# Programs of ScalarE and VectorE in another order, y steps one a block, and the first tap of the width-3 convolution on ScalarE

**Trace summary.** The page is one execution under the profiler, slowest core; times in us unless marked ns, Lnnn a source line. Parts: engine busy times, 40 slices in busy tenths (PEclk is TensorE's granted clock), DMA queues, the critical chain, the costliest instruction groups (busy, mean ns, idle before and its releaser), DMA issues.

```text
span 4728.9 us, 67279 instructions; the slowest of 8 cores (4693.4 to 4728.9 us)
## 1 busy us (share of the span) xinstructions
PE 3842.3 (81%) x22818; PEld 1787.8 (38%) x22818; DVE 3064.2 (65%) x4184; ACT 801.7 (17%) x1308; POOL 406.7 (9%) x772
## 2 busy tenths in 40 slices
PE   0139999999999899888867777889998798888882
PEld 0124444444444444444333333334443343333330
DVE  1452222688889988867766666788887566564454
ACT  1101111222111111111121121111111132221110
POOL 1111111000000000000100000000000000000000
PEclk9869999999999999999988888999999899999996
DMA  9799998676678777777766776766665799989998
GB/s 192 153 162 183 182 183 173 139 157 147 151 167 172 160 147 167 130 147 151 147 137 141 140 149 131 148 126 132 134 132 118 186 210 217 223 204 230 225 218 284
DMA packets 310161, 791.47 MB, mean 167 GB/s; under 512 B 35776, under 2 KB 85056, under 8 KB 309824
## 3 DMA queue, kind: packets, MB, share of 16 engines
q0 software_dynamic: 110592, 402.70, 52.0%
q1 hardware_dynamic: 174464, 359.30, 25.4%
q10 hardware_dynamic: 24768, 25.17, 1.8%
HBM read 1022.73 MB, written 166.99 MB: 252 GB/s over the span
## 4 chain that ended last, share of the span: by engine, by line
PE 35%; DMA 28%; DVE 16%; issue 12%; another core or an unknown queue 2%; ACT 2%; SPq 1%; DVEq 1%; ACTq 0%; POOL 0%; POOLq 0%
PE psY L441 19%; PE psZ L441 9%; DMA yu<-v_d 6%; PE psX L441 5%; DMA yu<-w_ada 5%; DMA yu<-zr_d 4%; DMA aq<-w_ada 4%; DVE acc L843 2%; DMA pl_d<-aq 2%; DMA ops<-pl_d 2%; DMA outT<-yu 1%; DVE wq L1120 1%; PE psS L431 1%; DVE tt L1112 1%
## 5 line engine op out<-in xcount | busy, mean ns | idle before, releaser
L441 PE MATMUL psY<-ops,wq 128*128 128x512 bf16 x6912 | 1575.2, 385 | 125.5 <-ACT ob L696 48.4
L441 PEld LDWEIGHTS psY<-ops,wq 128*128 128x128 bf16 x6912 | 682.3, 99 | 977.9 <-issue 193.1
L441 PE MATMUL psY<-ops,tt 128*128 128x512 bf16 x2304 | 598.5, 419 | 269.7 <-ACT ob L662 269.7
L843 DVE SCALAR_TENSOR_TENSOR acc<-ub,c_wB,acc 128x512 f32<-128x512 f32 (+1 forms) x928 | 628.0, 746 | 0.2 <-issue 0.2
L441 PE MATMUL psZ<-ops,tt 128*128 128x512 bf16 x2304 | 529.1, 383 | 33.3 <-DVE ops L1279 24.3
L441 PE MATMUL psZ<-ops,wq 128*128 128x512 bf16 x2304 | 529.6, 384 | 30.1 <-DVE ops L1211 18.5
L441 PE MATMUL psX<-ops,wq 128*128 128x512 bf16 x2304 | 533.8, 386 | 0.0
L1317 POOL DMA_DIRECT2D wq<-w_in x448 | 237.4, 530 | 2763.8 <-PE psZ L441 1266.9
L441 PEld LDWEIGHTS psY<-ops,tt 128*128 128x128 bf16 x2304 | 238.4, 106 | 597.6 <-issue 387.9
L441 PEld LDWEIGHTS psZ<-ops,tt 128*128 128x128 bf16 x2304 | 226.8, 99 | 314.0 <-issue 49.3
L441 PEld LDWEIGHTS psZ<-ops,wq 128*128 128x128 bf16 x2304 | 227.1, 99 | 310.9 <-issue 46.6
(11 more groups left out here) (167 smaller groups left out, 2650.6 us busy)
## 6 DMA issues: line engine op xcount, KB each, us to landing
wq<-w_in POOLq DMA_DIRECT2D x448, 512.0 KB, 7.4
wq<-w_out POOLq DMA_DIRECT2D x128, 512.0 KB, 13.8
yu<-w_ada POOLq DMA_DIRECT2D x102, 512.0 KB, 18.9
aq<-w_ada POOLq DMA_DIRECT2D x90, 512.0 KB, 9.5
raw_d<-ob SPq DMA_DIRECT2D x32, 1024.0 KB, 13.4
yu<-xT SPq DMA_DIRECT2D x64, 512.0 KB, 6.7
yu<-raw_d SPq DMA_DIRECT2D x118, 256.0 KB, 7.5
ops<-pl_d ACTq DMA_DIRECT2D x12, 2048.0 KB, 21.4
```

Source lines behind the costliest of these rows:

```text
L441: ins = e.matmul(out[:, 0:H], lhsT=weights[j], rhs=op(j, r), start=(start and j == 0), stop=(stop and j == KP - 1), skip_group_check=True)
L843: ins = e.scalar_tensor_tensor(out=out, in0=src, scalar=tap(k), in1=out, op0=ALU.mult, op1=ALU.add)
```

**Starting point.**

| | before |
|---|---|
| time, median of 3 | 4763.5 us |
| time of the profiled execution | 4730.44 us |
| its span, slowest core | 4728.9 us |
| spans of the 8 cores | 4693.4 to 4728.9 us |
| PE (TensorE) busy | 3842.3 us, 81% |
| DVE (VectorE) busy | 3064.2 us, 65% |
| ACT (ScalarE) busy | 801.7 us, 17% |
| granted TensorE clock, mean of the core | 0.924 |
| read from HBM | 1022.73 MB |

**Reference program.**

```python
h = _rmsnorm(x, norm_g[l]) * (1.0 + scale[:, None, :]) + shift[:, None, :]
proj = jnp.einsum("bsd,de->bse", h, w_in[l])
a_b, a_c, a_x, a_z, b_v, b_g, b_z = jnp.split(proj, SPLITS, axis=-1)
y_a = a_b * _causal_depthwise_conv(a_c * a_x, conv_a_w[l]) * jax.nn.silu(a_z)   # width 3
u = b_v * jax.nn.sigmoid(b_g)
u = _causal_depthwise_conv(u, conv_b_w[l]) + conv_b_b[l]                        # width 31
y_b = jax.nn.silu(_layernorm(u, ln_b_g[l], ln_b_b[l])) * jax.nn.silu(b_z)
y = jnp.concatenate([y_a, y_b], axis=-1)
x = x + gate[:, None, :] * jnp.einsum("bse,ed->bsd", y, w_out[l])
# after the layer: return _rmsnorm(x, final_g)
```

**Patch.** The order of blocks in the first two stages is new: of the zz blocks of p = 0, those of index 9 and up now follow their cx block and are finished in place (no y step), and 50 y steps are left in the second stage instead of 64, one a block, in two alternating sets of buffers. The late steps get four sets and the final scaling five (before: three each). On ScalarE the activations that finish a block move from its end to behind the next block's second eviction, and y steps sit between the third and fourth evictions. On VectorE the finishing work of a block moves behind taps, the taps have four positions a block instead of three, and the sum of squares works in place on the convolution's result. The first tap of the width-3 convolution, a multiplication by a column of weights, moves from VectorE to ScalarE.

```diff
...
+    fixed = []
     for k in range(CA // 2):
-        pairs0 += [block("cx", 0, 2 * k), block("cx", 0, 2 * k + 1)]
-        if k + 1 < CA // 2:
-            pairs0.append(block("bz", 0, k + 1))
-    mix0 = spread(0, [block("zz", 0, c) for c in range(CA)] + [block("bz", 0, 0)], pairs0, NWIN - CA - 1)
...
-    for grp in groups:
-        while c < CA and c * nv // CA <= len(mix1):
-            mix1.append(block("vg", 1, c))
-            c += 1
-        mix1 += grp
-    assert len(mix1) == NWIN
+        fixed += [block("zz", 0, k), block("bz", 0, k)]
+    fixed.append(block("zz", 0, CA // 2))
+    groups0 = [[block("cx", 0, k)] + ([block("zz", 0, k)] if k >= RZ else []) for k in range(CA)]
+    groups1 = [[block("cx", 1, k), block("zz", 1, k)]
+               + ([block("bz", 1, k - 3)] if 3 <= k < 3 + CA // 2 else []) for k in range(CA)]
+    mix0 = fixed + mixed(0, groups0, NWIN - len(fixed), 0)
+    mix1 = mixed(1, groups1, NWIN - NWIN // 14 - 6, 4)
...
-    job_start = [S0 + n * (2 * NWIN - S0) // NJ for n in range(NJ + 1)]
+    S1 = phase_start[1] + NWIN // 7
...
+    job_first, job_done = {}, {}
+    for half, (lo, hi) in enumerate(((S0, S1), (S1, 2 * NWIN))):
+        shut = ((phase_start[1] - 1, 3), (phase_start[1], 0), (2 * NWIN - 1, 3))
+        wins = [(b, k) for b in range(lo, hi) for k in range(4) if (b, k) not in shut]
...
+                n, k = half * CA + t // NOPS, t % NOPS
+                taps[key].append((n, k))
...
+        for hf in range(2):
+            todo.append((at[("zz", 1, j)] + 1, "ya", j, hf))
...
-            todo.append(("ya", 0, j, hf, at[("zz", 1, j)] + 1))
-            todo.append(("yb", 0, j, hf, LN[0] + 3))
-    end = 2 * NWIN - 2
-    for b in range(NWIN + 1, end + 1):
-        late = len(todo) > end + 1 - b
-        for pos in (1, 3):
-            ready = [t for t in todo if t[4] <= b]
-            if ready and (pos == 1 or late):
-                t = min(ready, key=lambda t: (t[4], t[0]))
-                todo.remove(t)
-                steps.append(t[:4] + ((b, pos), ((b, 2) if pos == 1 else (b + 1, 0)), 0))
-    assert not todo and steps[-1][5] <= (end + 1, 0)
-    NYM = len(steps)
-    for k in range(2 * CA):
-        b, pos = LN[1] + 3 + k // 3, k % 3
-        steps.append(("yb", 1, k // 2, k % 2, (b, pos), (b, pos + 1), k % 3))
...
+    for b in range(NWIN + 2, 2 * NWIN - 2):
+        ready = [t for t in todo if t[0] <= b]
+        if ready:
+            t = min(ready)
+            todo.remove(t)
+            steps.append(t[1:] + (b,))
+    assert not todo
...
+    lates = [(j, hf) for hf in (1, 0) for j in range(CA)]
+    NL = len(lates)
+    late_at = {}
+    for m in range(NL):
+        late_at[(LN[1] + 3 + m // 3, m % 3)] = m
...
-        ysl = [(yunit(4), yunit(5)), (yunit(6), yunit(7)), (vs[:, 0:H], vs[:, H:T])]
...
+        ysl = [(yunit(4), yunit(5)), (yunit(6), yunit(7))]
+        hh_f = bass.AP(hh, 0, [[KC * (HALO + 2), 128], [1, 2 * H]]).bitcast(F32)
+        lsl = ysl + [(vs[:, 0:H], vs[:, H:T]), (sq[:], hh_f)]
+        zb = [yunit(0, 2), yunit(2, 2), yunit(6, 2), vs[:], aq[:].bitcast(F32)]
...
-
-            if n < NYM:
-                return yunit(6).bitcast(BF16)[:, 0:H]
...
+        def y_out(n):
+
+            return ysl[n % 2][1].bitcast(BF16)[:, 0:H]
...
+            def silu_gate(n):
+
+                kind, j, hf, _ = steps[n]
+                z = ysl[n % 2][1]
                 w = 2 * j if kind == "ya" else 2 * CA + j
-                e.wait_ge(*loaded(n))
-                e.wait_ge(v_sb, small[at[("zz", 1, j) if kind == "ya" else shift_of_bz(j // 2)]] + 1)
-                e.activation(out=ysl[0][1], in_=ysl[0][1], func=AF.Silu, bias=shw[:, w:w + 1]).then_inc(a_sl, 1)
-
...
+            def late_silu(b):
+
+                s = b % 2
+                kind, p, i, w = blocks[b]
+                if kind == "cx":
+                    e.wait_ge(v_cp, n_co[b])
+                    e.activation(out=tile1(s), in_=pair(s, "12", 1), func=AF.Copy,
+                                 scale=cn["wA"][:, i * CONV_A:i * CONV_A + 1]).then_inc(a_cx, 1)
+                if kind == "vg":
+                    e.wait_ge(v_c22, b + 1)
...
+                if b > 0:
+                    late_silu(b - 1)
+
                 e.wait_ge(p_slot, 7 * b + 3)
                 e.activation(out=quad(s, "12"), in_=psY[s][:], func=AF.Copy).then_inc(a_y1, 1)
                 handover(b, 2)
...
+                if b - 1 in step_at:
+                    n = step_at[b - 1]
+                    if steps[n][0] == "yb":
+                        silu_ln(steps[n][1], ysl[n % 2][0], n + 1)
+                late_ln(b, 0)
+                late_ln(b, 1)
...
+                if b in done_job:
+                    csquare(done_job[b])
+                if b in step_at:
+                    silu_gate(step_at[b])
+
                 e.wait_ge(p_slot, 7 * b + 5)
                 if b > 0:
...
-                silus(b, 2)
                 hsquare(b, 1)
+                late_ln(b, 2)
...
+            def gated(b):
...
+                step(e.tensor_copy(out=column(s, -1), in_=cxc[:, i, :]))
+                e.wait_ge(v_s, own[0])
+                e.tensor_tensor(out=tile2(s), in0=tile1(s), in1=tile2(s), op=ALU.mult).then_inc(v_cp, 1)
...
                 if kind == "cx":
...
-                    step(e.tensor_scalar(out=tile1(s), in0=pair(s, "12", 1), scalar1=wa[0], scalar2=None,
-                                         op0=ALU.mult))
-                    step(e.tensor_copy(out=cxc[:, i, :], in_=column(s, H - 1)))
-                    after()
+                    e.wait_ge(a_cx, n_co[b])
                     for dst, src in ((quad(s, "11"), quad(s, "22", 1)), (quad(s, "21"), quad(s, "12"))):
...
+            def norm(vt, hf, p):
+                e.wait_ge(v_lr, 2 * (p + 1))
+                step(e.tensor_tensor(out=vt, in0=vt, in1=lnr[hf], op=ALU.mult))
+                after()
+                e.tensor_tensor(out=vt, in0=vt, in1=lnm[hf], op=ALU.add).then_inc(v_ya, 1)
+
+            def y_begin(n):
+
+                kind, j, hf, _ = steps[n]
+                x, z = ysl[n % 2]
+                e.wait_ge(*step_loaded(n))
+                if kind == "ya":
+                    e.wait_ge(a_sl, n + 1)
+                    e.wait_ge(*bias_ready("zz", j))
+                    e.scalar_tensor_tensor(out=x, in0=x, scalar=shw[:, 2 * j + 1:2 * j + 2], in1=z, op0=ALU.add,
+                                           op1=ALU.mult).then_inc(v_ya, 1)
+                else:
+                    norm(x, hf, 0)
+
+            def y_end(n):
+
+                x, z = ysl[n % 2]
+                if steps[n][0] == "ya":
+                    e.wait_ge(v_ya, n + 1)
+                    e.wait_ge(*co_loaded(n))
+                else:
+                    e.wait_ge(a_ls, n_yb[n])
+                    e.wait_ge(a_sl, n + 1)
+                e.tensor_tensor(out=y_out(n), in0=x, in1=z, op=ALU.mult).then_inc(v_y, 1)
+
...
+                conv_taps(b, 1)
+                if b > 0 and blocks[b - 1][0] != "out":
+                    post(b - 1)
...
+                late_end(b, 0)
+                late_end(b, 1)
+                late_begin(b, 2)
+                conv_taps(b, 2)
...
                 e.wait_ge(p_slot, 7 * b + 6)
                 e.wait_ge(a_y0, b + 1)
                 add(quad(s, "11"), psX[:], b, 0).then_inc(v_c11, 1)
-                ysteps(b, 3)
-                hsteps(b, 3)
-                hfinish(b, 3)
-                fins(b, 3)
-                if b == phase_start[3] + 1:
-                    zfinish(0, 1)
-                if b == phase_start[3] + 1:
-                    e.wait_ge(a_rz, 1)
-                    step(e.reciprocal(out=rz, in_=rz))
...
+                    e.wait_ge(*step_stored(n - 2))
+                sem_l = step_loaded(n)[0]
...
+                    stored(at[("zz", 0, j)])
+                    e.dma_start(out=z, in_=raw_d[j][:, 0, cols]).then_inc(sem_l, 16)
+                    e.dma_start(out=x, in_=raw_d[j][:, 1, cols]).then_inc(sem_l, 16)
...
+            def load_co(n):
+
+                kind, j, hf, _ = steps[n]
+                if kind == "ya":
+                    stored(at[("cx", 0, j)])
+                    e.wait_ge(v_ya, n + 1)
+                    e.dma_start(out=ysl[n % 2][1], in_=co_d[j][:, hf * H:(hf + 1) * H]).then_inc(co_loaded(n)[0], 16)
...
-                if b > 0:
-                    store_block(b - 1)
...
+                if b - 2 in step_at:
+                    store_step(step_at[b - 2])
+                if b - 1 in step_at:
+                    load_co(step_at[b - 1])
+                raw = b > 0 and blocks[b - 1][0] in ("zz", "bz") and b - 1 not in n_zz and b - 1 not in n_bz
+                if raw:
+                    store_block(b - 1)
+                if b in step_at:
+                    load_step(step_at[b])
+                if b > 0 and not raw:
+                    store_block(b - 1)
...
```

(195 more changed lines are left out.)

563 lines of the change are left out of this document (251 added, 312 removed).

**After the run.** The kernel now needs 9.5% less time.

The changed kernel took 4303.7 us (median of 4 executions), the kernel before 4760.9 us on the same chip: a ratio of 0.905 (95% interval 0.901 to 0.909), so 9.5% faster. The profiled execution of the changed kernel has a span of 4305.3 us on its slowest core, against 4728.9 us before: 423.6 us less. These medians are over all four executions each; ratios and all later comparisons leave out executions in which one die ran at a lower clock (fast ones alone: 4300.4 against 4758.3 us), and where that leaves one execution, no interval is given.

What follows compares the result with a forecast made beforehand. The prediction took TensorE to bound the kernel where the change acts, held up by its evictions. It summed 228 + 57 - 30 = 255 us off 4763 us to about 4510 us, range 4390 to 4670 us.

Steps and rivals of the forecast that it cites:

- waits for the three evictions of psY: TensorE's waits at L662, L696 and L710, 351 us over the span; 65% were to go, 228 us.
- Slow matmuls behind the waits: TensorE's matmuls after 47 waits cost up to 47 x 1.9 = 89 us; 65%, about 57 us, were to go.
- 30 us taken off for new waits: Allowance against the gain: VectorE's order has less slack in the first stage, and the convolution's first sixteen jobs are packed closer.
- The 442 of 500 us that the worry rested on: VectorE's busy time in the first stage, given as the reason to expect new waits there.
- The first tap and the vanished steps: The first tap leaves VectorE and some y steps vanish; said to lie off the path, with no gain counted.
- The finishing activations out of the next eviction's way: On ScalarE, a block's finishing activations move clear of the next block's first eviction; a helper without its own size.
- The rival, VectorE as the bound of both input stages (4880 us): 112 blocks each grow by 1.5 us, costing 168 us, with few waits recovered: about 4880 us; chance of slower 0.05.

**Why the time fell further than predicted.**

The main cause, shown: the y steps' loads stood in ScalarE's in-order program where TensorE needed the eviction behind them. With these loads left out of the kernel before (each step's activation then waits for the step before it instead, and all stays in its place), the second stage fell from 1804.5 to 1610.2 us and the kernel from 4760.9 to 4550.1 us. The other way round, with the loads of the changed kernel merely issued about 12 us later in a block, its second stage grew from 1489.9 to 2021.2 us and the kernel from 4303.7 to 4853.4 us, with 50 waits of 9.6 us for 50 steps. That explains 194 of the 315 us of the second stage. Another 40 us came back when the taps, the finishing activations and VectorE's product of a zz block with its convolution all went to their old places; 80 us of the stage, and the 109 us of the other stages, are measured but not traced to a part of the change.

The prediction was 4510 us (4390 to 4670), a gain of 255 us; measured were 4303.7 us and a gain of 457 us, 423.6 us by the profiled spans (the profiled execution of the kernel before was 30 us below its median). The direction was right, and so was the mechanism for the second stage; the time lies below the range. The sum of 255 us is 168.6 us short of the 423.6. Term by term:

- **The prediction expected 65% of the waits for the three evictions of psY to go, 228 of 351 us.** Measured: 350.6 to 88.8 us, so 262 us, 75%. That the total comes so near is luck, as two misses cancel. In the second stage nearly all went, 253.6 to 2.7 us, since one step a block with loads issued half a block ahead leaves none late; in the first, 37.3 us (an eviction at L696) fell to 3.1. But in the last two stages they rose from 59.6 to 83.1 us, where the prediction let more sets of buffers for late and final steps have the same effect. There ScalarE's first eviction now waits for the store of the block two before it to leave `ob` (40.2 and 83.2 us on ScalarE, before 15.3 and 9.4 us), with the DMA engines busy for 0.95 and 0.92 of the time. The two stages still got 25.3 and 21.1 us shorter, by other waits that went.
- **Slow matmuls behind the waits: 57 us, 65% of 47 x 1.9.** Measured: TensorE's busy time fell by 97.8 us. The price of one wait was about right (69 us in the second stage, where such waits fell from 38 to 3, is 2.0 us for each), but the 47 are the waits for one eviction, of 69 for all three, and 65% was too low a share.
- **Other waits of TensorE: not in the sum at all.** It also waited for VectorE's weight differences, for its sums over the activations at a stage's turn, and for psZ's eviction: 107.8 us in seven rows, of which 30.9 us for weight differences in the fourth stage; after the change 29.4 us. That is 78 us, less 16 us by which the wait for w_ada into `aq` grew (36.0 to 51.9 us), as TensorE now runs up against that load. The 62 us left are the largest single miss: the prediction summed the rows of one buffer and put all others at nothing, without a reason. Which part of the change removed them no run isolates.
- **30 us taken off for new waits, above all on VectorE in the first stage.** None came there: TensorE waited for VectorE's results in it for 6.0 us, at its start. The front and first stage together got 62.6 us shorter (49 us in the run with the loads issued later, which has the same program up to there), with VectorE busy for 1051.7 of the first stage's 1495.4 us. The 442 of 500 us that the worry rested on is high use, but not lateness: with the taps dealt out as before, the changed kernel's second stage grew by only 9 us. New waits came in the fourth stage instead, behind the stores named above.
- The four misses are 34, 41, 62 and 30 us, 167 of the 168.6 us that the sum was short.
- **The first tap and the vanished steps lie off the path.** For the tap this is borne out: with it back on VectorE the second stage took 5.9 us longer of 1489.9. The vanished steps were not tested.
- **The finishing activations out of the next eviction's way.** The prediction counted them among the helpers. Put back alone they cost 2.5 us in the second stage, which is less than executions of one program differ by. With them, the zz product and the taps all as before, the stage took 40 us longer.
- **The rival, VectorE as the bound of both input stages (4880 us),** did not come; VectorE's busy time in them rose from 66% to 70% and from 74% to 86% of a shorter stage, but TensorE waited for its sums only where a stage begins (6.0 us in the first, 7.2 us in the second).

**What to carry to other kernels.**

In an in-order engine that also evicts for TensorE, work out for each wait the time at which the next eviction is needed, and issue its load so that it ends before that; the length of the wait by itself does not tell its cost (5.47 us cost nothing, 15.09 us cost 6.88 and slow matmuls besides). When such waits go, add up the slow matmuls behind them and look at all of TensorE's waits, not only those booked on one buffer. And estimate stage by stage: one flat share hid that waits vanished in the second stage and grew in the last two, where evictions came to wait for the stores of earlier blocks. Of three old places in VectorE's and ScalarE's programs, two cost under 10 us in the second stage when put back alone, all three together 40 us; whether it takes all three was not tested.

**What the runs showed of the hardware.**

The price of an idle TensorE in the matmuls after it was larger than expected. Sixteen of them (128x128 by 128x512) take 3.62 us undisturbed. In the kernel before without its loads, they took 3.61 us after a wait of 0.93 us, 6.35 us after 10.01 us, and 6.06, 5.83, 5.72 and 5.66 us after four waits of 5.65 us. In the changed kernel, waits of 2.53, 2.83 and 3.18 us with sixteen one-column matmuls between were followed by 5.02, 5.30 and 6.07 us, one of 2.44 us by 3.61 us. Waits that cost nothing alone can cost when two stand close together: in the kernel without loads a wait of 1.23 us was followed by 3.61 us, as was the one of 0.93 us, but the two below, of 1.27 and 0.96 us, by 5.30 us:

```profile
2409.65 0.54 PE L412 MATMUL psS<-cact_b,aq 128*128 128x1 bf16 x16 [1.27 <-DMA aq<-w_ada]
2411.15 5.30 PE L441 MATMUL psY<-ops,tt 128*128 128x512 bf16 x16 [0.96 <-ACT ob L662]
2416.28 3.62 PE L441 MATMUL psZ<-ops,wq 128*128 128x512 bf16 x16
```

So idle stretches of equal length cost unequally (5.66 to 6.06 us after 5.65). Over the second stage the granted clock was 0.99 with 56 us of idle, 0.91 with 302 us and 0.87 with 492 us. The Trainium skill, page "TensorE: Matmul & The Clock Gate", section "Part 1: The HAM clock gate (the "warmup" mystery)", says that the engine falls to half its clock when it has been idle and returns to the full one once it is kept busy; these rows agree in that the sixteen matmuls behind a wait are slow and the next group is back at 3.62 us.
